# The first weights of a fused decoder step: one issuing engine or two

### What does this kernel compute?

```python
def swiglu(x, w1, w3, w2):
    return (jax.nn.silu(x @ w1) * (x @ w3)) @ w2
...
h1 = LN1(ALPHA * x  + 0.5 * swiglu(x, ffn1_w1, ffn1_w3, ffn1_w2))   # x: 512 + 32 tokens, 1024 wide
h2 = LN2(ALPHA * h1 + mixer(h1))
y  = LN3(ALPHA * h2 + 0.5 * swiglu(h2, ffn2_w1, ffn2_w3, ffn2_w2))  # hidden width 2816
```

### What was edited?

SP issues k-blocks 0, 2, 4 and 6. ScalarE issues 1, 3, 5 and 7, right behind its two pieces of x and ahead of its first activation. The data, their places, the semaphores and TensorE's program are the same.

```diff
+        def load_first(engine, k):
+
+            engine.dma_start(early[:, k, :], a["w_first"][k]).then_inc(k_in[k], 16)
+
         def load_x(engine, i):
...
             for k in range(KD):
                 for i in range(X_ON_ACT, len(X_PIECES)):
                     if X_PIECES[i][0] == k:
                         load_x(sp, i)
-                sp.dma_start(early[:, k, :], a["w_first"][k]).then_inc(k_in[k], 16)
+                if k % 2 == 0:
+                    load_first(sp, k)
             sp.dma_start(raw[:, EARLY, :], a["w"][0]).then_inc(w_in[EARLY], 16)
...
             for i in range(X_ON_ACT):
                 load_x(s, i)
+            for k in range(1, KD, 2):
+                load_first(s, k)
             s.wait_ge(warm, 1)
             s.activation(table[:, 4:5], prod[:, 0, 0:1], ACT.Silu)
```

### Where does the old version spend its time?

One profiled execution on the slowest core, in us unless ns is written; L12 is line 12 of the kernel. 1 busy time (PEld: TensorE's weight loads), 2 busy tenths in 40 slices (PEclk: granted clock), 3 DMA queues, 4 the chain that ended last, 5 costly groups with the idle time before them and its releaser, 6 DMA issues.

```text
span 339.5 us, 5388 instructions; the slowest of 8 cores (337.8 to 339.5 us)
## 1 busy us (share of the span) xinstructions
PE 332.0 (98%) x2008; PEld 277.0 (82%) x2008; DVE 266.8 (79%) x364; ACT 222.3 (65%) x334; POOL 40.1 (12%) x63
## 2 busy tenths in 40 slices
PE   6999999999999999999999999999999999999994
PEld 5999999999999999999936666678556665686893
DVE  0258877777777666678698998999999999998884
ACT  2278676676666654453457897975788877888651
POOL 0011110222210200063100920000000000000000
PEclk9999999999999999999999999999999999999999
DMA  6999999999999997766179999999699999999941
GB/s 159 306 328 340 300 322 350 316 331 310 323 233 357 313 324 231 234 182 188 25 223 289 317 338 328 341 319 319 228 265 314 343 321 341 335 324 335 311 124 33
DMA packets 28377, 95.23 MB, mean 281 GB/s; under 512 B 3832, under 2 KB 4888, under 8 KB 28284
## 3 DMA queue, kind: packets, MB, share of 16 engines
q1 hardware_dynamic: 27536, 92.33, 85.3%
q0 software_dynamic: 448, 2.23, 2.6%
q10 hardware_dynamic: 368, 0.33, 0.6%
HBM read 94.27 MB, written 0.61 MB: 280 GB/s over the span
## 4 chain that ended last, share of the span: by engine, by line
PE 97%; DMA 1%; DVE 1%; ACT 0%; issue 0%; ACTq 0%
PE psum L1173 26%; PE psum L1178 14%; PE psum L1179 14%; PE psum L1180 14%; PE psum L1172 12%; PE psum L1222 4%; PE psum L1191 3%; PE psum L1170 2%; PE psum L1301 2%; DMA act<-in_x 1%; PE psum L1171 1%; PE psum L1242 1%; PE psum L1254 1%; PE psum L1232 1%; PE psum L1249 0%; PE psum L1362 0%
## 5 line engine op out<-in xcount | busy, mean ns | idle before, releaser
L806 DVE TENSOR_TENSOR split_lo<-raw,split_hi 128x1024 fp32r<-128x1024 f32 x160 | 192.9, 1232 | 42.2 <-ACT split_hi L569 41.3
L569 ACT ACTIVATE split_hi<-raw 128x1024 fp32r<-128x1024 f32 x160 | 167.4, 1055 | 38.9 <-PE psum L1180 18.5
L1173 PE MATMUL psum<-x,split_hi 128*128 128x392 f32 x273 | 81.9, 361 | 0.0
L1172 PE MATMUL psum<-x,split_lo 128*128 128x196 f32 x273 | 69.9, 256 | 0.0
L1178 PE MATMUL psum<-split_hi,x 128*68 128x512 f32 (+2 forms) x134 | 52.2, 389 | 0.0
L1172 PEld LDWEIGHTS psum<-x,split_lo 128*128 128x128 f32 x273 | 52.1, 191 | 0.0
L1173 PEld LDWEIGHTS psum<-x,split_hi 128*128 128x128 f32 x273 | 51.4, 188 | 0.0
L1179 PE MATMUL psum<-split_hi,x 128*68 128x512 f32 (+2 forms) x134 | 51.0, 380 | 0.0
L1180 PE MATMUL psum<-split_lo,x 128*68 128x512 f32 (+2 forms) x134 | 50.8, 379 | 0.0
L1173 PE MATMUL psum<-hid,split_hi 128*128 128x392 f32 x168 | 49.4, 362 | 0.0
L1172 PE MATMUL psum<-hid,split_lo 128*128 128x196 f32 x168 | 42.8, 255 | 0.0
(11 more groups left out here) (232 smaller groups left out, 384.3 us busy)
## 6 DMA issues: line engine op xcount, KB each, us to landing
raw<-in_w SPq DMA_DIRECT2D x168, 512.0 KB, 14.1
raw<-in_w_first SPq DMA_DIRECT2D x8, 256.0 KB, 7.7
ln_rows<-in_ln_rows POOLq DMA_DIRECT2D x1, 1088.0 KB, 14.5
raw<-in_w SPq DMA_DIRECT2D x4, 256.0 KB, 9.0
consts<-in_consts POOLq DMA_DIRECT2D x1, 657.0 KB, 9.9
act<-in_x SPq DMA_DIRECT2D x3, 198.0 KB, 7.8
grp_w<-in_grp_w POOLq DMA_DIRECT2D x1, 256.0 KB, 7.5
act<-in_x ACTq DMA_DIRECT2D x2, 99.0 KB, 5.9
```

The source lines that it names most:

```text
L569: s.activation(split_hi[:, i % SPLITS], raw[:, u % RING], ACT.Copy).then_inc(hi_done, 1)
L806: v.tensor_tensor(split_lo[:, i % SPLITS], raw[:, unit_of(i) % RING], split_hi[:, i % SPLITS], ALU.subtract).then_inc(lo_done, 1)
L1172: pe.matmul(part, lo, x[:, 0, :], start=False, stop=False)
L1173: return pe.matmul(both, hi, x, start=False, stop=last)
```

### How long did it take before?

| | |
|---|---|
| time, median of 3 runs | 341.18 us (340.68 to 363.26) |
| profiled execution, its own time | 341.63 us |
| its span, slowest core (all: 337.8 to 339.5) | 339.5 us |
| PE (TensorE) busy | 332.0 us, 98% |
| DVE (VectorE) busy | 266.8 us, 79% |
| ACT (ScalarE) busy | 222.3 us, 65% |
| DMA | 95.23 MB, mean 281 GB/s |
| granted TensorE clock, mean of the slowest core | 0.998 |

### Faster or slower?

Change in run time: +0.73%.

| | before | changed |
|---|---|---|
| median of all 6 runs | 341.21 us | 343.91 us |
| median of 5 runs, without one of over 362 us | 341.18 us | 343.66 us |
| ratio, with 95% interval | | 1.0073 [1.0051, 1.0094] |
| profiled execution, its own time | 341.63 us | 344.50 us |
| its span, slowest core | 339.5 us (core 7) | 342.7 us (core 0) |

The kernel became slower by 0.73%, about 2.5 us. In some runs of every kernel the cores of one die or of both ran at a lower clock (up to 363 us here), and the second row, the ratios and the times of the experiments leave these runs out.

What follows compares the result with a forecast made beforehand. The prediction took TensorE as the bound, 97% of the chain of waits. Its start on k-block 1, later by 1.2 us after about half a microsecond given back, made 341.2 + 1.2 = 342.4 us, range 340.0 to 343.8.

Steps and rivals of the forecast that it cites:

- Slower, because block 1 stands behind x in ScalarE's queue and gets half of the rate: Start of the kernel: second piece of x lands near 8.4 us again, then k-block 1's 256 KB take 1.7 to 2.2 us.
- Block 1 begins at 10.1 to 10.6 us: First unit: TensorE starts k-block 1 at 10.1 to 10.6 us, where it began at 8.39 us before.
- Block 0 ends at 6.92 us and TensorE waits 1.47 us for x: First unit, kernel before: block 0's eight records take 1.51 us; the 1.47 us gap nearly limits any gain from earlier supply.
- The loss is the later start of block 1 alone, 1.2 us: First unit: TensorE runs 1.2 us later and, as the bound, carries this to the end of the kernel.
- Two queues raise the total rate a little, half a microsecond back: Early loads: even blocks and total rate come earlier, giving back by guess half a microsecond or a little more.
- ScalarE's table load ends at 4.76 us, ahead of x, and costs nothing: ScalarE's start: the table load moves 1.8 us later, from 1.68 to 3.48 us, ending before x has landed; no cost.
- Blocks 3, 5 and 7 cost nothing: ScalarE's later blocks: 2.2 us each at most, against 3.0 us of TensorE for two blocks, so no cost.
- The time, 342.4 us, range 340.0 to 343.8 us: Whole kernel: 341.2 + 1.2 = 342.4 us; chance 0.98 of staying within 2%, 0.01 each for faster or slower.

### Why was the prediction right in its direction and too small in its amount?

The main cause of the measured outcome: the k-block that TensorE needs second was put behind ScalarE's two pieces of x and into a second queue that shares the rate of the first. It landed at 8.9 us instead of 6.8 us (median of the cores). TensorE was idle for it, up to 2.4 us, and on seven of the eight cores was still or again at 1.2 GHz behind the wait: on core 0 the 56 matmul records of blocks 1 to 7 took 12.49 us instead of 10.37 us. From the fifth unit on, every core took the same 320.7 to 320.9 us in both kernels. So the 2.5 us (341.18 to 343.66 us, ratio 1.0073) all come from the start.

Point by point:

- *Slower, because block 1 stands behind x in ScalarE's queue and gets half of the rate.* Right in kind. The two queues moved 0.45 and 0.49 MB in the same 3 us, 310 GB/s together, against 304 GB/s in one queue before. The second piece of x did not land where it had, as forecast, but at 6.6 instead of 7.3 us in the median, and block 1 landed 2.3 us behind it; the sum had 1.7 to 2.2 us, where half of 228 GB/s makes 2.3 us for 256 KB. With block 1 alone moved to ScalarE and all others on SP, the ratio was already 1.0066 [1.0040, 1.0093].
- *Block 1 begins at 10.1 to 10.6 us.* Too late: 9.76 us on the slowest core, 8.18 to 9.70 us on the others.
- *Block 0 ends at 6.92 us and TensorE waits 1.47 us for x.* Wrong. I took the rate of 56 records in 10.60 us for block 0's eight. They took 2.98 us, at half the rate, on the slowest core of both kernels, as a row of the chain of waits already said for the kernel before. TensorE of the slowest core was busy from 5.41 us on without a hole, and a quicker supply of x had next to nothing to win there.
- *The loss is the later start of block 1 alone, 1.2 us.* This is the step that failed: a term is missing. The later start itself was sized well, 1.5 us in the median core (7.50 to 9.03 us) and 1.65 us on core 0. But the wait also lengthened the stretch at the slow clock, and the 56 records of blocks 1 to 7 took 1.6 us longer in the median (10.3 to 11.9 us) and 2.12 us on core 0; the prediction put this at nothing, as it took one rate for all records. With four extra products of TensorE in the wait, and the same late block, the median core got back 2.3 of its 2.8 us, 1.0 us of it from a slow stretch that the kernel before has too, and the ratio fell to 1.0021 [0.9992, 1.0051]. With the loads as before and only TensorE held until block 2 was there, the kernel took 344.2 us, ratio 1.0062 [1.0027, 1.0097]. The idle time is enough, and where it is filled most of the loss is gone, though two of seven runs with the extra products took as long as without them.
- *Two queues raise the total rate a little, half a microsecond back.* The rate rose by 2 to 4% at most: 239 GB/s over the first 16 us in the median core, against 230 GB/s before and 234 GB/s with the same loads in one queue and TensorE held. Half a microsecond was a guess, and no run shows how much of it reached block 1.
- *ScalarE's table load ends at 4.76 us, ahead of x, and costs nothing.* It ended at 5.3 us on core 0, behind x's landing at 4.9 us, but TensorE began block 0 at 4.94 us without it: no cost.
- *Blocks 3, 5 and 7 cost nothing.* Only because block 1 was later still. With block 1 back on SP and 3, 5 and 7 left on ScalarE, block 3 landed at 9.3 us, ahead of block 2 at 11.0 us, TensorE waited for block 2, and the kernel took 344.4 us, ratio 1.0078 [1.0052, 1.0104].
- *The time, 342.4 us, range 340.0 to 343.8 us.* It was 343.66 us, just within the range (343.91 us as the median of all six runs). The direction was right and the amount half of what it was: 1.2 us forecast, 2.5 us measured. That the range held it is luck: its upper end was not worked out from a slow clock.

What stays open: whether a second queue can bring the blocks at no cost. Half of every block from each engine gave 1.0057 [1.0033, 1.0080], but with twice as many issues and at a lower rate (205 against 230 GB/s in the first 16 us), and block 1 was complete only at 8.5 us.

### What carries over to other kernels?

Where the transfer engines are the limit, do not count on rate from a second issuing engine (here 2 to 4% at most); what it changes is the order in which bytes arrive. Keep loads that are needed in turn in one queue in that turn, or look at the landing of each one after they are spread. In the first microseconds count the matmuls per microsecond before costing a wait: TensorE may be at half of its clock, an idle stretch there costs its own length and may cost a longer slow stretch on top. Products thrown away in the wait can spare that second part: here they did in five of seven runs.

### What did the runs show of the hardware that was not expected?

- The granted clock of a core can stand at 1.00 while its matmuls run at half the rate. After the change this was so on core 0 (7 to 9 records in 2 us from 10 to 16 us, 14 later), while core 1 showed 0.50 with 8 records in 2 us.
- A longer idle time did not always cost more. In the changed kernel core 5 was idle for 1.60 us ahead of block 1 and its 56 records took 9.53 us, the full rate; core 7 was idle for 1.02 us and they took 11.60 us. Core 5 had the same span as before to 0.1 us (338.6 and 338.7 us). What decides between the two was not found.
- Two queues that both hold work shared the transfer engines almost evenly, 0.45 and 0.49 MB in 3 us.
- With the early blocks in halves of 64 partitions from two engines, a core moved 205 GB/s in the first 16 us instead of 230, although its DMA engines were at least as busy (a share of 0.85 to 0.91 against 0.80 to 0.85). Why was not looked into.
